# Two orders of work in the routing rounds of a PEER kernel: TensorE's leftover combine and query product, ScalarE's query copies and GELU

### Which function is being tuned?

```python
def peer_ffn(h, w_q, sub_keys, expert_u, expert_v):      # T = 1024 tokens, D = 1024
    q = (hf @ w_q).reshape(T, PEER_HEADS, 2, D_HALF)      # 8 heads, 2 halves of 128
    s = jnp.einsum('thid,hind->thin', q, sub_keys)
    sv, si = lax.top_k(s, TOPK)                           # 16 of 128 keys for each half
    cand = (sv[:, :, 0, :, None] + sv[:, :, 1, None, :]).reshape(T, PEER_HEADS, TOPK * TOPK)
    cidx = (si[:, :, 0, :, None] * N_KEYS + si[:, :, 1, None, :]).reshape(...)
    top_s, pos = lax.top_k(cand, TOPK)                    # 16 of 256 pairs for each head
    eidx = jnp.take_along_axis(cidx, pos, axis=-1)
    gates = jax.nn.softmax(top_s, axis=-1)
    # for each block of 128 tokens: hb, eb, gb are its rows of h, eidx and gates
    u = expert_u[eb]                                      # 128 gathered rows a token
    act = jax.nn.gelu(jnp.einsum('thkd,td->thk', u, hb)) * gb
    return jnp.einsum('thk,thkd->td', act, expert_v[eb])
```

### Which lines change?

In each routing round ScalarE issues the GELU of the round's first section ahead of the copies of `query(b, 1)`, and TensorE issues `query(b, 1)` ahead of the combine that is left over from the round before. The first two lines of a ScalarE round, the diagonals of that leftover section, stay where they are. Nothing else differs.

```diff
@@ ScalarE, def round(b, more=True)
                 s0, s1, s2 = sections(b)
                 if s0 > 0:
                     diagonals(s0 - 1)
+                gelu(s0)
                 query(b, 1)
                 if more:
                     norm(b + 1)
-                gelu(s0)
                 diagonals(s0)
                 spread_out(b, 0)
                 gelu(s1)
@@ TensorE, def round(b, more=True)
                 s0, s1, s2 = sections(b)
+                query(b, 1)
                 if s0 > 0:
                     combine(s0 - 1)
-                query(b, 1)
                 combine(s0)
                 if more:
                     turn(b + 1)
```

### Where does the old version spend its time?

One profiled execution on the slowest core, in us unless ns is written; L12 is line 12 of the kernel. 1 busy time (PEld: TensorE's weight loads), 2 busy tenths in 40 slices (PEclk: granted clock), 3 DMA queues, 4 the chain that ended last, 5 costly groups with the idle time before them and its releaser, 6 DMA issues. The chain is left out here.

```text
span 3173.3 us, 36384 instructions
## 1 busy us (share of the span) xinstructions
PE 2514.0 (79%) x10823; PEld 1498.1 (47%) x10823; DVE 2293.9 (72%) x5560; ACT 616.3 (19%) x1137; POOL 1845.0 (58%) x1833
## 2 busy tenths in 40 slices
PE   6779898475466656364656999999999999999994
PEld 1356565274244534233433555555555555555552
DVE  0079898557697997899985767766767767666766
ACT  1022222211121212133431111111111111111113
POOL 0067776205565665676654666666666666665661
PEclk9889999787787868677777999999999999999997
DMA  9600002227798889989999999999999999999994
GB/s 341 243 1 1 0 0 95 88 69 268 271 324 316 306 292 323 332 300 391 381 419 355 409 374 413 365 412 367 415 405 377 409 368 415 367 415 365 415 404 159
DMA packets 291109, 949.51 MB, mean 299 GB/s; under 512 B 29773, under 2 KB 67201, under 8 KB 288440
## 3 DMA queue, kind: packets, MB, share of 16 engines
q0 software_dynamic: 185376, 675.36, 55.3%
q1 hardware_dynamic: 105192, 271.22, 22.4%
q10 hardware_dynamic: 432, 1.57, 0.1%
HBM read 904.77 MB, written 43.28 MB: 299 GB/s over the span
## 5 line engine op out<-in xcount | busy, mean ns | idle before, releaser
L854 POOL DMA_INDIRECT slots<-in_expert_u,wanted x640 | 721.5, 1127 | 475.4 <-issue 177.8
L854 POOL DMA_INDIRECT slots<-in_expert_v,wanted x640 | 782.7, 1223 | 364.7 <-issue 174.7
L1780 PE MATMUL s_dense_ps<-hT_d,uT 128*128 128x384 f32 x2048 | 683.5, 487 | 0.0
L1789 PE MATMUL y_dense_ps<-v_tile,coef_dense 128*128 128x512 f32 x1536 | 680.5, 592 | 1.4 <-DVE coef_dense L1844 1.4
L897 DVE SCALAR_TENSOR_TENSOR y_all<-slots,coef_d,y_all 128x1024 f32<-128x1024 f32 x384 | 497.1, 1295 | 29.9 <-DVE coef_dense L1844 13.3
L1780 PEld LDWEIGHTS s_dense_ps<-hT_d,uT 128*128 128x128 f32 x2048 | 380.2, 191 | 238.8 <-issue 2.2
L862 DVE CUSTOM_DVE_ANT_0 slots<-slots,h_d 128x1024 f32<-128x1024 f32 x384 | 447.4, 1224 | 20.4 <-DVE coef_dense L1844 15.5
L1789 PEld LDWEIGHTS y_dense_ps<-v_tile,coef_dense 128*128 128x128 f32 x1536 | 281.9, 190 | 308.5 <-issue 306.1
L862 DVE CUSTOM_DVE_ANT_0 slots<-slots,h 128x1024 f32<-128x1024 f32 x256 | 299.8, 1224 | 32.7 <-DMA slots<-in_expert_u,wanted 30.3
L1006 PE MATMUL y_ps<-slots,diag 128*32 128x512 f32 x1024 | 157.1, 752 | 184.8 <-DMA slots<-in_expert_v,wanted 129.1
L1736 ACT COPY uT<-uT_ps 128x512 f32<-128x512 f32 x256 | 149.4, 584 | 662.1 <-PE uT_ps L1772 662.1
(11 more groups left out here) (202 smaller groups left out, 2409.6 us busy)
## 6 DMA issues: line engine op xcount, KB each, us to landing
u_tile<-in_expert_u SPq DMA_DIRECT2D x128, 512.0 KB, 8.6
v_tile<-in_expert_v SPq DMA_DIRECT2D x128, 512.0 KB, 6.8
table_scratch<-part SPq DMA_DIRECT2D x4, 6144.0 KB, 20.8
g_tile<-table_scratch SPq DMA_DIRECT2D x64, 384.0 KB, 9.7
w_ada_sb<-in_w_ada SPq DMA_DIRECT2D x8, 2048.0 KB, 13.2
slots<-in_expert_u,wanted POOLq DMA_INDIRECT x640, 8.5
slots<-in_expert_v,wanted POOLq DMA_INDIRECT x640, 8.3
w_out_sb<-in_w_ada SPq DMA_DIRECT2D x4, 2048.0 KB, 15.2
```

What stands on the lines that cost most here:

```text
L854: pool.indirect_dma_start(self.slots[:, j, :], None, table, bass.IndirectOffsetOnAxis(ap=self.wanted[:, p, j:j + 1], axis=0)).then_inc(sel ...
L1780: ins = pe.matmul(s_ps[:, :], uT[:, s % 2, t, :], hT[:, t, :], start=(t == 0), stop=(t == DT - 1))
L1789: ins = pe.matmul(y_ps[d][i][:, :], coef[:, s % 2, d * P:(d + 1) * P], v_tile[:, s % RING, i * BANK:(i + 1) * BANK], start=first, stop=last)
```

### How fast was the old version?

| | |
|---|---|
| median of 3 | 3180.16 us (3172.46 to 3181.94) |
| profiled execution | 3175.03 us, span 3173.3 us |
| granted TensorE clock, mean | 0.892 |
| busy share PE / DVE / ACT / POOL | 79% / 72% / 19% / 58% |
| 640 to 1300 us of the span, most of the routing: PE / DVE / ACT / POOL busy | 399.49 / 518.22 / 134.44 / 361.38 us of 660 |
| the same stretch: granted clock, DMA share, GB/s | 0.79, 0.78, 275 |

### What was predicted before the run?

No engine was full; VectorE's order of work set the routing's pace. A net 7 to 12 us per pair gave 21 to 36 us, of which 24 was taken from 3180.16 us: 3156 us, range 3130 to 3186.

### Did it help?

| | before | after |
|---|---|---|
| median of 4 (lowest to highest) | 3177.36 us (3172.46 to 3181.94) | 3156.84 us (3154.2 to 3161.17) |
| profiled execution / its span | 3175.03 / 3173.3 us | 3154.2 / 3152.5 us |
| granted TensorE clock, mean | 0.892 | 0.897 |
| routing, from the first gates of block 0 to those of block 7 | 624.4 us | 610.4 us |

What follows compares the result with a forecast made beforehand.

Steps and rivals of the forecast that it cites:

- The wait that goes: Routing rounds: VectorE's GELU wait vanishes, 19.7 us in a long round and up to 4 us in a short one.
- The chain that gives back: Short rounds: leftover combine behind score product, copy, GELU and dots, some 18 us later; GpSimd's next gathers about 15 us later.
- the give-back: Each pair of rounds: the late combine, through the later gathers, returns 6 to 12 us of what was gained.
- some slower gathers: Routing: gathers slow down under a denser queue; subtracted from a pair's gain without a size of its own.
- the 7 to 12 us net: Each pair of rounds: the gain left after the time returned through later gathers and a denser queue, 7 to 12 us.
- routing gain of 24 us: Routing: 24 us taken out of 21 to 36 us for three long rounds among seven.
- Nothing behind the routing changes.: Stages after the routing: claimed unchanged, so the routing's gain should reach the end; no size of its own.

### Why the prediction came near, and which of its sizes was off

The change made the kernel faster, 3156.84 us against 3177.36 us (ratio 0.9937, 0.9915 to 0.9959), because VectorE no longer stands in front of its coefficient product for a GELU that ScalarE had queued behind the query copies: that wait went from 71.1 us in the routing to nothing. Most of it was given back. The two reorderings together make the combine left over from the last round late in every short round (those that begin with the first half of the ring's slots), and with it GpSimd's refill of the slots; and a load of h in one long round, which the old wait had covered, now holds VectorE up. A pair of rounds below is a long round (block 2, 4 or 6) with the short one behind it.

- **The wait that goes.** The prediction put 19.7 us on the GELU wait of a long round and up to 4 us on that of a short one, and had them vanish, since TensorE could start the query product about 30 us sooner. They did: six waits of 2.0 to 21.6 us, 71.1 us in all, are gone from the trace. In the round of block 4 the query product starts 11.2 us before the gates product with which the round begins, and 17.8 us after it in the kernel before: 29 us sooner.
- **The chain that gives back.** It said that in a short round the combine would stand behind the score product, that behind ScalarE's copy, that behind the GELU and that behind the dots, some 18 us later than before, with GpSimd's next gathers about 15 us later. In the round of block 5 the combine starts 15.9 us after the last gates product, and 2.8 us before it in the kernel before: 18.8 us later. GpSimd's refill starts 18.7 us after the gates product, 2.8 us before the change: 15.9 us later. The cause is shown: with both edits in the long rounds alone the kernel took 3131.02 us and the short rounds returned to between 77.7 and 82.5 us, within 1.2 us of before; with both in the short rounds alone it took 3210.04 us, slower than before.
- **The step that was loosely sized: the give-back, put at 6 to 12 us for each pair of rounds, and "some slower gathers", which got no price.** From 23.7 us gained, 6 to 12 given back leave 11.7 to 17.7 us; the 7 to 12 us net that the prediction went on with hold some 5 us more for the slower gathers. From the lengths of the rounds, the first two pairs gained 9.7 and 9.6 us, where GELU waits of 25.0 and 23.8 us had gone, so 15.3 and 14.2 us were given back: more than 12, but with the unpriced term the net came out as forecast. VectorE's waits for rows in these pairs account for nearly all of it, 15.0 and 13.0 us against 0.6 and 0 us before.
- **The step that it left out: the load of h in the round of block 6.** The last pair lost 5.0 us where a GELU wait of 22.4 us had gone. The load's 2 MB start when the last dots of block 0 end; rows gathered beside it landed in about 18 us instead of 6.3 to 7.6. Before, VectorE passed that time in its 20.4 us GELU wait. Once that wait was gone, a wait of 14.2 us for rows stood in its place. With the load cut to 16 of 1024 columns and the rest of the change kept, that round fell from 91.7 to 79.2 us, the last pair gained 9.8 us, as the others do, and the time fell from 3156.84 to 3148.48 us. The Trainium skill, page "DMA: Bandwidth & Descriptors", section "Issuing engines are not separate DMA queues", states that DMAs issued by different engines run on the same 16 DMA engines and interleave. One would expect from it that a load issued by SyncE can slow GpSimd's gathers, and the trace agrees (17.8 to 18.4 us with the load, 6.6 to 6.7 us with it cut).
- **Why the number still fitted.** The forecast of 3156.0 us stood on a routing gain of 24 us, three pairs at 8, taken from 3180.16 us. The routing gained 13.9 us in the profiled executions: pairs of 9.7 and 9.6 us, more than 8, the last one at a loss of 5.0, and the first round 0.3 us longer. The two executions differ by 20.8 us because 2.7 us in the table stage and 3.8 us ahead of the routing came on top, neither more than such executions differ by among themselves; and the median of the kernel before came out 2.8 us lower than the one that the forecast started from. The closeness is largely luck; the sign and the mechanism are not.
- **"Nothing behind the routing changes."** This holds for the dense pass and what follows, 1474.7 us before and 1474.4 us after; the table stage ahead of it took 356.5 and 353.8 us, within the 353.8 to 360.1 us of all the kernels measured here.
- **What it did not ask: whether both edits are needed.** Neither needs the other. TensorE's reordering alone took 3124.22 us and ScalarE's alone 3135.53 us, against 3156.84 us for both. Either one alone is enough to free the GELU, but for one wait of 8.4 us: with TensorE's, the query product and its copies are mostly over before the dots end; with ScalarE's, the GELU is ahead of them. Only together do they tie the combine to the end of the dots: in the round of block 5 it starts 15.9 us after the gates product with both, 5.9 us after it with TensorE's alone and 2.8 us before it with ScalarE's alone.

How the 15.3 and 14.2 us given back in the first two pairs divide can be read in part from the kernel with both edits in the long rounds alone. Its pairs gained 15.8 and 18.0 us, and GELU waits of 3.9 and 4.8 us were left in them, so they gave back about 5 and 1 us. Some 10 to 13 us of each pair thus hang on the short round's order. The 5 us that stay in the first pair, 4.1 of them a wait for rows in round 2, remain open.

### What carries over to other kernels?

When two engines with in-order queues are both reordered, write down the chain across both queues: an early GELU on ScalarE is harmless as long as TensorE has nothing urgent behind ScalarE's copy, and an early query on TensorE is harmless as long as that copy can go out at once. Try each edit alone before both, and look at each kind of round by itself, since the same edits won up to 16 us in one and lost 6 to 10 us in the other. A wait that is taken away may have been covering a transfer; look for what lands during it.

### What did the runs show of the hardware?

Gathers issued by GpSimd landed in 17.8 to 18.4 us (medians) while a load of 2 MB issued by SyncE was under way, and in 6.6 to 6.7 us with that load cut to 16 of 1024 columns. In the kernel before they took as long beside the load (17.7 to 18.1 us), but VectorE stood for the GELU meanwhile. On which part of the way the two meet, no run here separates.

TensorE's 16 score products of a group took 2.05 us at a granted clock of 1.00 (2.4 GHz), with 1.10 us idle ahead of them, and 3.78 us at 0.50 (1.2 GHz) in the round of block 5 with both edits, after 10.09 us idle. So the late copy cost TensorE 1.7 us there on top of the wait.

ScalarE's table load for the GELU does not wait for the GELU's inputs: with the GELU put first it ran at 1055.45 for 1.28 us, and the GELU at 1068.54. In the kernel before it ran at 1109.41, between the norm and the GELU (1110.70), with the dots long done. Put first, the load of 1.28 us is hidden as well. The Trainium skill, page "ScalarE: Activation LUTs", section "What ACT_TABLE_LOAD costs", gives 1283 ns for the load, as the trace has it, and about 1380 ns of drain on top. The trace shows no such second part here, and the measurement decides: norm start 1108.24 and 1.15 us, load start 1109.41, GELU start 1110.70.
